# Reordering one attention loop of a two-block transformer kernel: the rotary unit, the value products and the gate scaling change places

## The diff under test

The units keep their arithmetic; their order and that of the work around them changes. The rotary unit moves from before the gate unit of an odd head to the end of that head, behind the last scores. The value products of head h-2 move, at odd heads from 3 on, between `qn` and `kn`; those of head h-1 follow the rotary unit at the end of odd heads 1, 3 and 5, and even heads have none. On VectorE the gate's scaling moves behind the row maxima, and the rotation and `mix_values` move with the units. On ScalarE the third split of the shares moves behind the first exponential, and weights are split ahead once more in the middle of the scores. GpSimd scales the shares at the same place for all heads, behind the split of the gate weights. The order of the list also sets which of the two banks each unit gets.

```diff
--- before.py
+++ after.py
@@ -102,10 +102,9 @@
     units += [("p_out", m, 8) for m in range(6)]
     units += [("qr", 0, 3), ("p_out", 6, 8), ("vn", 1, 4), ("p_out", 7, 8), ("vn", 0, 4)]
     for h in range(HEADS):
-        units += [("qn", h, 3), ("kn", h, 1)]
+        units += [("qn", h, 3), ("kn", h, 1), ("agate", h, 8)]
         if h % 2 and h < HEADS - 1:
             units += [("qr", (h + 1) // 2, 3)]
-        units += [("agate", h, 8)]
     units += [("a_out", m, 8) for m in range(8)]
     for h in range(RH):
         units += [("rq", 2 * h, 8), ("rq", 2 * h + 1, 8), ("rk", 2 * h, 8), ("rk", 2 * h + 1, 8)]
@@ -525,17 +524,15 @@
                     if n == UNIT[f] + 6 + NR:
                         add_square(r, 6)
                 for h in range(HEADS):
-                    follows = UNIT[("agate", h + 1) if h < HEADS - 1 else ("a_out", 1)] + 1
-                    rotated_next = (h + 1) % 2 == 1 and h + 1 < HEADS - 1
-                    if n == follows - (1 if rotated_next else 0):
+                    if n == UNIT[("agate", h + 1) if h < HEADS - 1 else ("a_out", 1)] + 1:
                         pool.wait_ge(p_summed, h + 1)
                         for b in range(TB):
                             nc.gpsimd.tensor_tensor(p_sb[:, b], p_sb[:, b], sm(STAT + 4 + b).broadcast_to([P, T]),
                                                     ALU.mult).then_inc(p_ready, 1)
-                    if n == follows and 0 < h < HEADS - 1:
-                        pool.wait_ge(ya_high, h)
-                        nc.gpsimd.tensor_tensor(y_lo[:, h - 1], tmp[:, 0], y_hi[:, h - 1].bitcast(F32),
-                                                ALU.subtract).then_inc(ya_ready, 1)
+                        if 0 < h < HEADS - 1:
+                            pool.wait_ge(ya_high, h)
+                            nc.gpsimd.tensor_tensor(y_lo[:, h - 1], tmp[:, 0], y_hi[:, h - 1].bitcast(F32),
+                                                    ALU.subtract).then_inc(ya_ready, 1)
                 w = UNITS[n][2] * P
 
                 pool.wait_ge(w_high, n + 1)
@@ -908,11 +905,9 @@
             for h in range(HEADS):
                 g = h - 1
                 unit("qn", h, CH, CL)
+                if h % 2 and h > 1:
+                    latent_products(g - 1)
                 unit("kn", h, lambda k: cq_hi[:, 3], lambda k: cq_lo[:, 3])
-                if h % 2 and h < HEADS - 1:
-                    unit("qr", (h + 1) // 2, CH, CL)
-                if g > 0:
-                    latent_products(g - 1)
                 unit("agate", h, H, L)
                 if g >= 0:
                     shares_turned(g, 0)
@@ -925,6 +920,9 @@
                     shares_turned(g, 3)
                 latent_scores(h, 2)
                 latent_scores(h, 3)
+                if h % 2 and h < HEADS - 1:
+                    unit("qr", (h + 1) // 2, CH, CL)
+                    latent_products(g)
             g = HEADS - 1
             unit("a_out", 0, YH, YL, part=range(6), ready=mixed_values)
             latent_products(g - 1)
@@ -1327,6 +1325,7 @@
             for h in range(HEADS):
                 g = h - 1
                 following = UNIT[("qn", h + 1) if h < HEADS - 1 else ("a_out", 0)]
+                turning_unit = UNIT[("qr", (h + 1) // 2)] if h % 2 and h < HEADS - 1 else following
                 i = at("qn", h)
                 if h > 0:
                     act.wait_ge(s_done, 4 * h)
@@ -1349,11 +1348,13 @@
                 if g >= 0:
                     shares_high(g, 0)
                     shares_high(g, 1)
-                    shares_high(g, 2)
                 scores_exp(h, 0)
                 if g >= 0:
+                    shares_high(g, 2)
+                scores_exp(h, 1)
+                split_ahead(turning_unit)
+                if g >= 0:
                     shares_high(g, 3)
-                scores_exp(h, 1)
                 scores_exp(h, 2)
                 scores_exp(h, 3)
                 split_ahead(following)
@@ -1928,6 +1929,8 @@
                 dve.wait_ge(qn_high, h + 1)
                 v.tensor_tensor(qn_lo, psum_of(UNIT[("qn", h)]), qn_hi.bitcast(F32), SU).then_inc(qn_low, 1)
                 dve.wait_ge(qn_low, counted(qn_low))
+                if h % 2 and h > 1:
+                    mix_values(g - 1)
                 dve.wait_ge(kn_high, h + 1)
                 v.tensor_tensor(kn_lo, psum_of(UNIT[("kn", h)]), kn_hi.bitcast(F32), SU).then_inc(kn_low, 1)
                 dve.wait_ge(kn_low, counted(kn_low))
@@ -1935,13 +1938,6 @@
                     values_low(0)
                 elif h % 2 == 0:
                     queries_low(h // 2)
-                elif h < HEADS - 1:
-                    turn_queries((h + 1) // 2)
-                if g > 0:
-                    mix_values(g - 1)
-                dve.wait_ge(unit_done, UNIT[("agate", h)] + 1)
-                v.tensor_tensor(sg_a[:, h % 2], psum_of(UNIT[("agate", h)]), rstd_a, M).then_inc(agate_scaled, 1)
-                dve.wait_ge(agate_scaled, counted(agate_scaled))
                 if g >= 0:
                     shares_low(g, 0)
                     shares_low(g, 1)
@@ -1953,9 +1949,15 @@
                     shares_low(g, 3)
                 scores_max(h, 2)
                 scores_max(h, 3)
+                dve.wait_ge(unit_done, UNIT[("agate", h)] + 1)
+                v.tensor_tensor(sg_a[:, h % 2], psum_of(UNIT[("agate", h)]), rstd_a, M).then_inc(agate_scaled, 1)
+                dve.wait_ge(agate_scaled, counted(agate_scaled))
                 dve.wait_ge(p_exp, 4 * h + 4)
                 v.reciprocal(sm(STAT + 4, TB), sm(STAT + 4, TB)).then_inc(p_summed, 1)
                 dve.wait_ge(p_summed, counted(p_summed))
+                if h % 2 and h < HEADS - 1:
+                    turn_queries((h + 1) // 2)
+                    mix_values(g)
             g = HEADS - 1
             mix_values(g - 1)
             for b in range(TB):
```

## The computation

```python
q = (rms_norm(cq, q_norm_g) @ w_uq).reshape(B_, T, MLA_HEADS, dqk)
q = jnp.concatenate([q[..., :MLA_QK_NOPE], apply_rope(q[..., MLA_QK_NOPE:], cos, sin)], axis=-1)
kv = (rms_norm(ckv, kv_norm_g) @ w_ukv).reshape(B_, T, MLA_HEADS, MLA_QK_NOPE + MLA_V_DIM)
k = jnp.concatenate([kv[..., :MLA_QK_NOPE], k_rope_of_all_heads], axis=-1)
v = kv[..., MLA_QK_NOPE:]
def attend(q_blk):
    s = jnp.einsum('bqhd,bkhd->bhqk', q_blk, k) * scale
    p = jax.nn.softmax(s, axis=-1)
    return jnp.einsum('bhqk,bkhd->bqhd', p, v)
...
y = jnp.concatenate([a, b], axis=-1) * jax.nn.silu(gate)
return y @ w_out
```

## The kernel as it stood

| | before |
|---|---|
| time, median of 3 runs | 1783.57 us (1779.11 to 1784.19) |
| time of the profiled execution | 1783.57 us |
| its span | 1781.8 us |
| mean granted TensorE clock | 0.978 |
| TensorE matmul busy | 1679.7 us (94%) |
| VectorE busy | 1017.6 us (57%) |
| ScalarE busy | 857.6 us (48%) |
| GpSimd busy | 720.7 us (40%) |
| chain that ended last: TensorE, VectorE, ScalarE, GpSimd | 80%, 12%, 3%, 2% |

### Profiler output for the unedited kernel

How to read it: one execution, slowest core, us unless ns; L and a number is a source line. 1 busy time by engine, 2 the same in 40 slices (tenths; PEclk the granted TensorE clock), 3 DMA queues, 4 the chain that set the end, 5 groups by cost and what they waited for, 6 DMA issues and landing times.

```text
span 1781.8 us, 19550 instructions
## 1 busy us (share of the span) xinstructions
PE 1679.7 (94%) x7340; PEld 1352.4 (76%) x7340; DVE 1017.6 (57%) x1164; ACT 857.6 (48%) x1057; POOL 720.7 (40%) x349
## 2 busy tenths in 40 slices
PE   3999999999979999999999899899989999999997
PEld 2678787777768788788787677777878878788875
DVE  6676777677448819716622675465437474254642
ACT  3666777677344325424343422466644444244442
POOL 1233333343445444444453334344644241441523
PEclk7999999999989999999999999999999999999998
DMA  9333333322213322233232223111222121331312
GB/s 352 118 118 119 118 107 123 126 84 94 82 55 106 95 95 95 92 119 97 83 94 63 79 85 91 59 41 41 83 72 95 60 95 48 95 106 37 106 48 71
DMA packets 48766, 166.89 MB, mean 94 GB/s; under 512 B 5408, under 2 KB 9120, under 8 KB 48160
## 3 DMA queue, kind: packets, MB, share of 16 engines
q1 hardware_dynamic: 48672, 165.64, 28.4%
HBM read 163.52 MB, written 2.10 MB: 93 GB/s over the span
## 4 chain that ended last, share of the span: by engine, by line
PE 80%; DVE 12%; ACT 3%; POOL 2%; issue 2%; DMA 1%; SPq 0%; DVEq 0%; ACTq 0%
PE lin L575 16%; PE lin L576 15%; PE lin L577 15%; PE big L575 5%; PE big L576 5%; PE big L577 5%; POOL w_lo L542 2%; DVE tmp L1484 1%; DVE scr L1460 1%; DVE scr L1854 1%; DVE scr L1740 1%; PE m_o L694 1%; PE big L674 1%; DVE y_hi L1749 1%; PE m_a L611 1%
## 5 line engine op out<-in xcount | busy, mean ns | idle before, releaser
L542 POOL TENSOR_TENSOR w_lo<-raw,w_hi 128x1024 fp32r<-128x1024 f32 (+4 forms) x275 | 638.2, 2326 | 1001.6 <-ACT w_hi L1009 1001.4
L575 PE MATMUL lin<-h_hi,w_hi 128*128 128x512 f32 x984 | 395.8, 402 | 17.3 <-POOL w_lo L542 17.1
L576 PE MATMUL lin<-h_lo,w_hi 128*128 128x512 f32 x984 | 384.5, 391 | 0.0
L577 PE MATMUL lin<-h_hi,w_lo 128*128 128x512 f32 x984 | 384.5, 391 | 0.0
L1009 ACT ACTIVATE w_hi<-raw 128x1024 fp32r<-128x1024 f32 (+4 forms) x275 | 273.4, 994 | 223.9 <-DVE x L1758 75.1
L575 PEld LDWEIGHTS lin<-h_hi,w_hi 128*128 128x128 f32 x984 | 185.8, 189 | 64.5 <-POOL w_lo L542 22.9
L576 PEld LDWEIGHTS lin<-h_lo,w_hi 128*128 128x128 f32 x984 | 185.9, 189 | 41.1 <-issue 4.1
L577 PEld LDWEIGHTS lin<-h_hi,w_lo 128*128 128x128 f32 x984 | 185.6, 189 | 39.5
L575 PE MATMUL lin<-y_hi,w_hi 128*128 128x512 f32 x324 | 129.6, 400 | 11.5 <-issue 3.2
L576 PE MATMUL lin<-y_lo,w_hi 128*128 128x512 f32 x324 | 127.9, 395 | 0.0
L577 PE MATMUL lin<-y_hi,w_lo 128*128 128x512 f32 x324 | 127.6, 394 | 0.0
(11 more groups left out here) (425 smaller groups left out, 2868.4 us busy)
## 6 DMA issues: line engine op xcount, KB each, us to landing
raw<-weights SPq DMA_DIRECT2D x245, 512.0 KB, 3.6
slab<-ada SPq DMA_DIRECT2D x32, 512.0 KB, 4.2
scr<-ada SPq DMA_DIRECT2D x16, 512.0 KB, 6.3
raw<-weights SPq DMA_DIRECT2D x12, 192.0 KB, 2.4
x<-x_t SPq DMA_DIRECT2D x2, 1024.0 KB, 6.0
out_t<-scr SPq DMA_DIRECT2D x8, 256.0 KB, 2.2
rgw<-rg_w SPq DMA_DIRECT2D x1, 1024.0 KB, 5.8
scr<-inv_counts SPq DMA_DIRECT2D x1, 1024.0 KB, 5.8
```

The costliest lines, as they stand in the source:

```text
L542: nc.gpsimd.tensor_tensor(w_lo[:, s, 0:w], raw[:, s, 0:w], w_hi[:, s, 0:w].bitcast(F32), ALU.subtract).then_inc(w_split, 1)
L575: nc.tensor.matmul(psum_of(n), wh, hi(k), start=(k == 0), stop=False)
L576: nc.tensor.matmul(psum_of(n), wh, lo(k), start=False, stop=False)
L577: last = nc.tensor.matmul(psum_of(n), wl, hi(k), start=False, stop=(k == nk - 1))
```

## Forecast, written ahead of the run

TensorE was taken as the limit in the eight-head loop, with only its 9.4 us idle time to win. 6.8 + 3.2 - 4.3 - 0.9 = 4.8 us saved gave 1778.8 us, range 1773 to 1784.5.

## Timing with the edit

The kernel now needs 0.7% more time.

The changed kernel takes 1795.07 us against 1782.08 us before (medians of 4 runs each). The ratio is 1.007, with a 95% interval of 1.0051 to 1.0089: the change makes the kernel slower by 0.7%, some 13 us. The 23 executions of the changed kernel on record lie between 1789.70 and 1798.58 us; the profiled one is quick (1790.03 us, span 1788.8 us).

A forecast was written before the change was run, and what follows sets the result against it.

The forecast's parts named there:

- the estimate of what ScalarE loses: At three even heads, ScalarE loses the product stretch covering its chain of two table loads: 0.3 us each, 0.9 us.
- The bank waits: At heads 1, 2, 4 and 6 the gate unit follows kn into qn's bank and waits for qn_lo: 4.3 us.
- The gate units' wait for GpSimd: Waits for w_lo at heads 1, 3 and 5, 3.56 and twice 0.85 us, were to go.
- the rotary unit's wait for `qn_lo`: Three waits of about 1.08 us at heads 1, 3 and 5 were to go, 3.2 us.
- the first saving: Gate weights split ahead of GpSimd's scaling at heads 1, 3 and 5: 6.8 us saved, 1.5 of it clock.
- The way to the other side: ScalarE's chain at heads 2, 4 and 6 ends 3 us late, with 1.5 us clock per gap: about 1791 us; slower 0.08.

## Afterwards

### Why the prediction was wrong

The prediction was 1778.8 us, 4.8 us faster than the 1783.57 us it started from; the kernel became some 13 us slower.

**The main cause.** On ScalarE the change puts the third and fourth split of the shares behind the first and second exponential. An exponential needs VectorE's row maximum; VectorE's next maximum stands behind its low part of those same shares. So each engine waits for the other in turn, with 1.6 to 2.0 us of idle time at each step, and the scores of head 1 end 3.2 us later (11.02 instead of 7.79 us from the first shares to the reciprocal). The measured price of this order: with the old order alone put back, the changed kernel took 1775.49 instead of 1795.07 us, 19.6 us less (18.4 us if each is taken against the kernel before as timed beside it, as the two were timed apart). With the new order alone put into the kernel before, that took 1804.29 instead of 1780.86 us, 23.4 us more. In the changed kernel the delay reaches TensorE through VectorE (low parts and rotation late); in the kernel before with this order it does so through ScalarE, which splits the gate weights and `qn` behind the late exponentials.

The Trainium skill, "PSUM — Partial Sum Buffer", section "Engine vs sequencer instructions", says that the queues of ScalarE, VectorE and GpSimd are strictly first in, first out. The trace agrees: the shares that ScalarE made at 1151.29 us had left TensorE at about 1149.7 us (transposes from 1149.04, 0.63 us long), while ScalarE stood idle for 1.71 us, up to 1150.48 us, before the exponential ahead of them.

**The step that failed.** It was the estimate of what ScalarE loses: 0.3 us at each of three even heads, 0.9 us in all, for table loads no longer covered by products. That part of the diff which moves the shares behind the exponentials had no term in the sum at all; it was put at nothing without a reason. Its cost is 18 to 20 us. The table loads cost nothing: in the changed kernel's head 2 ScalarE had its table loaded and primed by 1169.91 us and began the shares at 1172.76, after an idle time of 2.85 us:

```profile
1169.71 0.20 ACT L1346 ACTIVATE small<-eps 128x1 f32<-128x1 f32 x1
1172.76 0.60 ACT L1313 ACTIVATE scr_r<-m_a 128x512 fp32r<-128x512 f32 x1 [2.85 <-issue]
```

(The first line is a one-column exponential behind the table load.) With the old order of the shares put back, they cost nothing at head 2 either: the table was primed by 1169.38 us, while the transposes that the shares need ran to 1169.92.

**The bank waits.** The gate unit writes into the bank of `qn` and was expected to wait for `qn_lo` at heads 1, 2, 4 and 6, 4 x 1.08 = 4.3 us. Where VectorE is in time, this held: with the shares put back the waits are 0.97 us at head 1 and 1.36 us at heads 2, 4 and 6, 5.1 us in all. In the changed kernel they are 6.8 us: 0.97 us at head 1, some 1.7 us at heads 2, 4 and 6, and 0.2 us at heads 3, 5 and 7. Not foreseen was that `kn` of an even head takes the bank of the rotary unit, which VectorE reads for 0.69 + 2.85 us of rotation. In the changed kernel the rotation begins at 1158.78 us, about 3 us after the unit's end, and `kn` waits 1.3 us at each of three heads; with the shares put back it begins 0.11 us after the unit, and `kn` doesn't wait.

**What went as expected.** The gate units' wait for GpSimd fell from 6.2 to 1.0 us and the rotary unit's wait for `qn_lo`, 3.2 us, went. Without the ScalarE order of the shares the rest of the change saved 5.4 us (ratio 0.9965, 0.9954 to 0.9976), close to the 4.8 us forecast for the whole. Some luck is in that: the bank waits took 0.8 us more than forecast and the table loads 0.9 us less. And the reason given for the first saving, that GpSimd splits the gate weights ahead of its scaling, was only half of it. With the shares and the split of weights in the middle of the scores both put back, GpSimd kept that new order and head 1's gate unit still waited 2.52 us, since ScalarE's half of the split came late; the kernel took 1778.94 us. So some 3.5 of the 5.4 us come from that middle split, which had no term in the prediction (the intervals of the two ratios, 0.9965 and 0.9986, just meet). In the changed kernel it lets GpSimd make head 1's gate weights 10.8 us after the first matmul of head 0's gate unit; with only that split taken out they came 13.1 us after it, and the time rose by some 10 us, to 1805.2 us.

**The way to the other side.** As the strongest way to a slower kernel the prediction named a ScalarE chain 3 us too late, 1791 us. ScalarE was the right engine and the size was near by luck, as the place was wrong: it was to lie behind `kn` at even heads, in the table loads, and it lies in the scores of every head from 1 on.

Not all of the 12.4 us of the loop is in the listed waits. TensorE's waits in the loop rose from 14.1 us (9.4, and 4.7 behind head 7) to 21.6 us, which is 7.5 us. About half of the rest goes with the clock, granted at 0.91 and 0.85 in two stretches of 20 us of the loop: 19 of its matmuls of 512 columns ran 0.6 us or longer, 7 before the change, and such matmuls start 0.43 us apart instead of 0.23, some 2.4 us for 12 more. The other half, an estimate, goes with the slower start behind each of ten more waits, some 0.25 us each: at 1156.11 us the matmul starts 0.89 us after the one ahead of it, of which 0.50 us is the listed wait and 0.23 us the usual step, and the next one follows after 0.33 us.

### What to carry to other kernels

When two engines work on one buffer in turn, write both queues side by side and follow the releases: an instruction that waits for the other engine must not stand ahead of the one that this engine is waiting for. Moving a ready instruction behind a waiting one cost the wait three times per head here, and ScalarE, 48% busy, still set the pace. Before such a change is judged as a whole, each part of it is worth a run: here one part of it cost 18 to 20 us and hid 5.4 us that the others saved.

### What the runs showed of the hardware

The clock doesn't follow from the length of a gap alone. In the changed kernel the pair of gaps ahead of the gate unit (1.33 or 1.34 and 1.70 or 1.72 us) was followed by first matmuls of 0.76 and 0.77 us at heads 2 and 4, but of 0.47 us at head 6. Behind the former came matmuls of 0.63 us, at the lower of TensorE's two levels (1.2 and 2.4 GHz), and the stretches of 20 us that hold them were granted 0.91 and 0.85. The same 2.71 us gap behind head 7 was followed by one of 0.79 us before the change and of 0.50 us after it. The changed kernel's times spread with the mean granted clock of the run: 1790.03 us at 0.981, 1797.11 and 1797.47 us at 0.976.
